# Top-16 expert rows gathered in U and V pairs, each row weighted at once, in a fused two-block network on one core

## The chip, the core and the metric

The kernel runs on one core of a Trainium2 chip. Its engines are TensorE (PE, with its weight loads as PEld), VectorE (DVE), ScalarE (ACT), GpSimd (POOL) and the DMA queues; SyncE (SP) issues the plain loads. The metric is the device time of one execution in microseconds (us), lower is better. Before the change it is 1356.82 us, the median of 3 runs (1354.72 to 1361.79).

## The reference

The program computes two network blocks on 16 meta tokens and 256 real tokens of width 1024. The first block ends in a retrieval of single-neuron experts, and this is the part that the change touches:

```python
s1 = einsum('thd,hkd->thk', q[:, :, 0], sub_keys1)      # 8 heads, 128 keys a side
s2 = einsum('thd,hkd->thk', q[:, :, 1], sub_keys2)
v1, i1 = top_k(s1, 16);  v2, i2 = top_k(s2, 16)
cand = v1[..., :, None] + v2[..., None, :]              # 256 sums
sc, pos = top_k(cand, 16)
eidx = take_along_axis(i1 * 128 + i2, pos)              # 16 of 16384 experts for each head and token
gates = softmax(sc)
act = gelu(einsum('nkd,nd->nk', expert_u[eidx], x))     # a dot product with 1024 numbers for each
y = einsum('nk,nkd->nd', gates * act, expert_v[eidx])   # and a weighted sum of 1024-wide rows
```

For each of the 256 tokens 8 x 16 rows of `expert_u` and 8 x 16 rows of `expert_v` are read, 4 KB each in fp32: 268 MB in all. After it come a norm, the second block's norm, its input projection (`w_in_2`), windowed attention beside a gated recurrence, and a feed-forward layer.

## The kernel before, in words

A token sits on a partition, so the 256 real tokens are two tiles of 128. A **unit** is one tile and one head: 16 units, in the order tile 0 with heads 0 to 7, then tile 1. For a unit, one **gather** is an indirect DMA by POOL which fetches the k-th expert row of all 128 tokens: 128 rows of 4 KB, 512 KB. There are 16 gathers of U and 16 of V in a unit, 512 in all, issued at L476 (`gather_u`) and L486 (`gather_v`). U rows land in a ring of eight buffers in `wblk[2]`, `wblk[3]`, V rows in a ring of eight in `wblk[4]`, `wblk[5]`. Before this stage `wblk[2]` and `wblk[3]` hold `w_out` and `wblk[4]`, `wblk[5]` hold the query weights `w_peer_q`, so the U ring is free when the mixer's output product is done (`mix_made`) and the V ring when the last head's queries are (`pq_made` 8, PE L1725).

The engines each follow their own written order; semaphores bind them:

- **DVE** runs `route(u)` (L1145 to L1210): the two top-16 lists of the sub-keys, 256 sums, the top 16 of these, and the expert numbers `uidx`. It is one block of some 35 small instructions. Then `unit_dots` (L1229): 16 instructions that each multiply a landed U row by the token (`hn2`) and sum, 1024 numbers on each partition. In a unit's turn, `route(u+2)` comes first, then the 16 dot products of unit u+1. `unit_weights` (L1237) multiplies gates by activations for a whole unit, and L1258 adds the unit's result from PSUM to `h`.
- **ACT** makes `gelu` of a unit's 16 dots at once (L738), then sixteen 128 x 128 diagonal matrices `diag` with the weights (L748), and the softmax exponentials (L718).
- **PE** multiplies each diagonal matrix by its V row (L1744): two halves of 512 columns, summed over the 16 rows of the unit in one of two PSUM pairs.
- **POOL** alternates: `gather_u(u+1, k)`, `gather_v(u, k)`. U therefore runs a unit ahead of V: 16 U gathers stand alone at the start, and 16 V gathers alone at the end. A gather of U waits for the dot product that frees its buffer, a gather of V for the PE step that frees its own.

After the last V row come the last sum (L1258), the final norm and the second block's norm of tile 1 (L1286 to L1305), six transposed pieces split into two fp32r parts each (L935, L775, L1280), and then the first product of the second block (PE L1772). While the last V rows are summed, eight of the second block's weight chunks are split into their two parts by ACT (L769) and DVE (L1273).

Of the kernel before, what the change touches and what calls it, by code (L numbers as in the profile page):

```python
# [12 lines left out]
P = 128  # L13
# [18 lines left out]
PASSES = UNITS // 2  # L32
A_PASSES = PASSES // REAL + 1

# [5 lines left out]
ROUTE_STEPS = 19  # L40
V_PRIME = 16
# [84 lines left out]
def two_blocks_kernel(nc, x, meta1, meta2, cols, rows, w_in, w_gate, w_out, w_peer_q, keys, expert_u,  # L126
# [7 lines left out]
    with ExitStack() as ctx:  # L134
# [94 lines left out]
        score = at(8, [UNITS + 1, 2 * NKEYS])  # L229
        scoref = at(8, [(UNITS + 1) * 2 * NKEYS])  # L230
        keyT = at(42, [HEADS, NKEYS])
        diag = at(34, [TOPK, P])
        cur = at(46, [2, 256])
# [16 lines left out]
        uidx = small2[:, 0:32].bitcast(U32).rearrange("p (a b) -> p a b", a=2)  # L250
        vidx = small2[:, 192:224].bitcast(U32).rearrange("p (a b) -> p a b", a=2)
        dots = small2[:, 32:64].rearrange("p (a b) -> p a b", a=2)
        gate = small2[:, 64:96].rearrange("p (a b) -> p a b", a=2)
        ggel = small2[:, 96:128].rearrange("p (a b) -> p a b", a=2)
        gw = small2[:, 128:160].rearrange("p (a b) -> p a b", a=2)
        ex16 = small2[:, 160:176]
        iota16 = small2[:, 176:192]
# [6 lines left out]
        uT = at(28.5, [KD, TOK])  # L264
        q2T = at(37, [4, SEQ])
        k2T = at(41, [TOK])
        v2 = at(42.25, [3, KVH, P])
# [36 lines left out]
        def w2_high(m):  # L304
            b, s = W2_CHUNKS[m][1:]
            return wblk_r[b][:, s * KD * P:(s + 1) * KD * P].rearrange("p (k n) -> p k n", k=KD)

        uTh = wblk_r[4][:, KD * P:KD * P + KD * TOK].rearrange("p (k n) -> p k n", k=KD)
        uTl = at(28.5, [KD, TOK], R32)
# [119 lines left out]
        def _(pool):  # L429
# [41 lines left out]
            def gather_u(u, p, k):  # L471
                s = k % RING

                pool.wait_ge(S("u_used"), u * TOPK + k + 1)
                pool.sem_inc(S("gather_turn"), 1)
                nc.gpsimd.indirect_dma_start(  # L476
                    out=uring[s], out_offset=None, in_=expert_u,
                    in_offset=bass.IndirectOffsetOnAxis(ap=uidx[:, p, k:k + 1], axis=0),
                ).then_inc(S(f"u_row{s}"), 16)

            def gather_v(u, p, k):
                s = k % RING

                pool.wait_ge(S("v_used"), u * TOPK + k + 1 + V_PRIME - RING)
                pool.sem_inc(S("gather_turn"), 1)
                nc.gpsimd.indirect_dma_start(  # L486
                    out=vring[s], out_offset=None, in_=expert_v,
                    in_offset=bass.IndirectOffsetOnAxis(ap=vidx[:, p, k:k + 1], axis=0),
                ).then_inc(S(f"v_row{s}"), 16)

            def gather_pass(b, last):
                for p in range(2):
                    u = b * 2 + p

                    ahead = not (last and p == 1)
                    if ahead:
                        pool.wait_ge(S("uidx_ready"), u + 2)
                    pool.wait_ge(S("vidx_ready"), u + 1)
                    for k in range(TOPK):
                        if ahead:  # L500
                            gather_u(u + 1, 1 - p, k)
                        gather_v(u, p, k)

            pool.wait_ge(S("mix_made"), REAL)
            pool.wait_ge(S("uidx_ready"), 1)
            for k in range(TOPK):
                gather_u(0, 0, k)
            pool.wait_ge(S("pq_made"), HEADS)
            with pool.Fori(0, PASSES - 1) as b:
                gather_pass(b, False)  # L510
            gather_pass(PASSES - 1, True)


# [22 lines left out]
        def _(act):  # L536
# [171 lines left out]
            def unit_scores(u, p):  # L708

                if not isinstance(u, int) or u >= 2:  # L710
                    act.wait_ge(S("cur_used"), u - 1)
                nc.scalar.activation(cur[:, p, :], scoref[:, bass.ds(u * 256, 256)], ACT.Copy)\
                    .then_inc(S("cur_ready"), 1)

# [6 lines left out]
            for c in range(1, HEADS + 1):  # L721
                if c < HEADS:
                    queries_out(c)
                scores_out(c - 1)
                if c <= 2:

                    act.wait_ge(S("score_ready"), REAL * (c - 1) + 1)
                    unit_scores(c - 1, c - 1)
                if c == 4:
                    gate_exps(0)  # L730


            act.wait_ge(S("score_ready"), UNITS)
            act.wait_ge(S("hn2T_ready"), 5)

            def gelu_dots(u, p):
                act.wait_ge(S("u_used"), (u + 1) * TOPK + RING)
                nc.scalar.activation(ggel[:, p, :], dots[:, p, :], ACT.Gelu).then_inc(S("gelu_ready"), 1)  # L738

            def weights_pass(b, last):  # L740
                for p in range(2):
                    u = b * 2 + p

                    act.wait_ge(S("gw_ready"), u + 1)
                    for k in range(TOPK):

                        act.wait_ge(S("v_used"), u * TOPK + k + 1)
                        nc.scalar.activation(diag[:, k, :], ident[:, :], ACT.Copy, scale=gw[:, p, k:k + 1])\  # L748
                            .then_inc(S("diag_ready"), 1)
                    if not last:  # L750

# [1197 lines left out]
```

## Time and profile before

| what | value |
|---|---|
| median of 3 runs | 1356.82 us (1354.72 to 1361.79) |
| span of the profiled execution, first to last instruction | 1345.8 us |
| median of the runs less that span | 11.0 us |
| PE busy | 1041.7 us, 77% of the span |
| DVE busy | 742.1 us, 55% |
| POOL busy | 599.6 us, 45% |
| ACT busy | 370.3 us, 28% |
| DMA moved | 340.80 MB, 268.73 MB of it by POOL's queue |

The page lists no time of its own for the profiled execution beside its span; it is read here as the span plus what lies around it, 11.0 us by the median. A group's row gives the engine, the operation, what it writes and reads, how often it runs, its busy time in us and the mean of one in ns, and then the idle time of the engine just before those instructions with what ended it. The gathering stage runs from 270.9 us to some 1027 us of the span: more than half of the kernel.

### The profile page before, as it was taken

Reading aid. Unit: us, or ns where it says so; the run is one execution under the profiler, and the core shown is the slowest. Engines: PE = TensorE matmul, PEld = TensorE weight load, DVE = VectorE, ACT = ScalarE, POOL = GpSimd, SP = SyncE. Lnnn points to the kernel's source line nnn. Section 1 sums busy time; section 2 is a strip of 40 time slices with the busy share of each in tenths; the row PEclk is TensorE's granted clock in tenths of the full one; section 3 lists DMA queues with packets and bytes.
Section 4 is the critical chain, followed back from the end, with each engine's and each line's share of the span. In section 5 each row is a group of like instructions: output and inputs, shape, how many; then the busy total and the mean of one; then the engine's idle time right before and its main releaser. Section 6 shows DMA issues by size and latency. Waiting matters only on the chain.

```text
span 1345.8 us, 13456 instructions
## 1 busy us (share of the span) xinstructions
PE 1041.7 (77%) x3960; PEld 614.1 (46%) x3960; DVE 742.1 (55%) x1592; ACT 370.3 (28%) x784; POOL 599.6 (45%) x569
## 2 busy tenths in 40 slices
PE   5989997846667766666666577676787989799997
PEld 5777773632222222222222122222234964788995
DVE  5332304477557755675667477557454583656643
ACT  5254321122211221122022122201134271444532
POOL 0000000067787777877777777777773000000000
PEclk8987687878999999999999989999998989899998
DMA  9301307079999999999999989999993152155530
GB/s 363 126 1 60 128 0 296 1 249 342 385 330 373 400 377 354 353 368 362 360 364 381 340 317 379 375 365 354 382 369 115 63 217 96 64 187 188 187 125 32
DMA packets 104185, 340.80 MB, mean 253 GB/s; under 512 B 10080, under 2 KB 10096, under 8 KB 104016
## 3 DMA queue, kind: packets, MB, share of 16 engines
q0 software_dynamic: 73856, 268.73, 53.7%
q1 hardware_dynamic: 30288, 71.55, 14.6%
q8 instruction: 22, 0.36, 0.1%
q14 instruction: 19, 0.16, 0.0%
HBM read 339.20 MB, written 1.05 MB: 253 GB/s over the span
## 4 chain that ended last, share of the span: by engine, by line
PE 46%; DMA 23%; issue 12%; POOL 10%; DVE 7%; ACT 2%; POOLq 0%; SPq 0%; DVEq 0%; ACTq 0%
DMA wblk<-in_expert_v,small 18%; PE banks L1573 13%; PE banks L1744 9%; PE banks L1558 7%; PE banks L1886 7%; POOL wblk L476 5%; POOL wblk L486 5%; DMA wblk<-in_expert_u,small 4%; PE banks L1772 3%; PE banks L1843 2%; PE banks L1701 2%; DVE wblk L1229 2%; PE banks L1725 1%; PE banks L1522 1%; PE banks L1775 1%
## 5 line engine op out<-in xcount | busy, mean ns | idle before, releaser
L1744 PE MATMUL banks<-wblk,area 128*128 128x512 f32 x1024 | 504.2, 619 | 236.5 <-DMA wblk<-in_expert_v,small 226.1
L1744 PEld LDWEIGHTS banks<-wblk,area 128*128 128x128 f32 x1024 | 178.1, 192 | 562.0 <-issue 469.1
L1229 DVE SCALAR_TENSOR_TENSOR wblk<-wblk,area 128x1024 f32<-128x1024 f32 x256 | 306.4, 1224 | 206.9 <-DMA wblk<-in_expert_u,small 206.9
L476 POOL DMA_INDIRECT wblk<-in_expert_u,small x256 | 291.9, 1140 | 154.1 <-DVE small L1208 67.9
L486 POOL DMA_INDIRECT wblk<-in_expert_v,small x256 | 289.1, 1129 | 79.5 <-issue 59.7
L738 ACT ACTIVATE small<-small 128x16 f32<-128x16 f32 x16 | 3.4, 215 | 524.1 <-DVE wblk L1229 524.1
L1886 PE MATMUL banks<-area_r 128*128 128x256 f32 x512 | 93.6, 286 | 2.2 <-DVE area_r L1459 2.2
L1573 PE MATMUL banks<-wblk_r,area_r 128*128 128x512 f32 x384 | 87.8, 389 | 0.0
L449 POOL TENSOR_SCALAR_AFFINE_SELECT wblk<-wblk 128x128 f32<-128x128 f32 x32 | 8.6, 294 | 170.0 <-DVE wblk L1006 132.8
L1886 PEld LDWEIGHTS banks<-area_r 128*128 128x128 f32 x512 | 81.1, 194 | 2.8 <-DVE area_r L1459 2.6
L1573 PEld LDWEIGHTS banks<-wblk_r,area_r 128*128 128x128 f32 x384 | 71.8, 188 | 14.7
L748 ACT ACTIVATE area<-ident,small 128x128 f32<-128x128 f32 x256 | 76.5, 387 | 5.8 <-DVE small L1237 5.8
L1886 PE MATMUL banks<-area_r,wblk_r 128*128 128x256 f32 x256 | 73.0, 285 | 0.0
L1573 PE MATMUL banks<-area 64*128 64x128 f32 (+7 forms) x248 | 48.9, 380 | 4.2 <-DVE area L1028 1.8
L1558 PE MATMUL banks<-area_r,wblk_r 128*128 128x256 f32 (+1 forms) x288 | 46.3, 331 | 6.4 <-DVE area_r L954 4.3
L1886 PEld LDWEIGHTS banks<-area_r,wblk_r 128*128 128x128 f32 x256 | 49.7, 194 | 0.0
L1558 PEld LDWEIGHTS banks<-area_r,wblk_r 128*128 128x128 f32 x288 | 44.8, 235 | 7.8 <-DVE area_r L954 4.4
L1558 PE MATMUL banks<-wblk_r,area_r 128*128 128x512 f32 (+1 forms) x192 | 48.2, 413 | 0.0
L1522 PE MATMUL banks<-ident,area 128*128 128x128 f32 (+1 forms) x96 | 18.3, 353 | 34.4 <-DVE area L929 11.1
L1441 DVE TENSOR_TENSOR wblk_r<-wblk,wblk_r 128x1024 fp32r<-128x1024 f32 x32 | 38.5, 1223 | 9.8 <-ACT wblk_r L855 9.8
L1573 PEld LDWEIGHTS banks<-area 64*128 64x128 f32 (+2 forms) x248 | 36.7, 234 | 15.2 <-issue 7.8
L1494 DVE TENSOR_TENSOR area<-area 128x256 f32<-128x256 f32 x32 | 13.6, 425 | 54.2 <-ACT area L896 54.2
(265 smaller groups left out, 1216.0 us busy)
## 6 DMA issues: line engine op xcount, KB each, us to landing
wblk<-in_w_ff SPq DMA_DIRECT2D x16, 2048.0 KB, 8.8
wblk<-in_w_in SPq DMA_DIRECT2D x8, 2048.0 KB, 11.2
wblk<-in_w_out SPq DMA_DIRECT2D x4, 2048.0 KB, 7.8
wblk<-in_w_peer_q SPq DMA_DIRECT2D x2, 2048.0 KB, 10.2
wblk<-in_expert_u,small POOLq DMA_INDIRECT x256, 6.1
wblk<-in_expert_v,small POOLq DMA_INDIRECT x256, 6.1
area<-in_w_in SPq DMA_DIRECT2D x1, 3072.0 KB, 14.9
row<-in_rows SPq DMA_DIRECT2D x1, 2564.0 KB, 21.6
```

The source lines that it names most:

```text
L476: nc.gpsimd.indirect_dma_start(out=uring[s], out_offset=None, in_=expert_u, in_offset=bass.IndirectOffsetOnAxis(ap=uidx[:, p, k:k + 1], ax ...
L486: nc.gpsimd.indirect_dma_start(out=vring[s], out_offset=None, in_=expert_v, in_offset=bass.IndirectOffsetOnAxis(ap=vidx[:, p, k:k + 1], ax ...
L748: nc.scalar.activation(diag[:, k, :], ident[:, :], ACT.Copy, scale=gw[:, p, k:k + 1])\
L1229: nc.vector.scalar_tensor_tensor(out=uring[s], in0=uring[s], scalar=1.0, in1=hn2[:, tile, :], op0=ALU.mult, op1=ALU.mult, accum_out=dots[: ...
L1441: nc.vector.tensor_tensor(ff_low(stage, c), ff_low(stage, c, F32), ff_high(stage, c), ALU.subtract).then_inc(S("w_split"), 1)
L1522: ins = nc.tensor.transpose(ps(b)[:, k * P:k * P + n], src[:, c * P:c * P + P], ident[0:n, 0:n])
L1558: ins = nc.tensor.matmul(out_, w, x_, start=(k == 0 and i == 0), stop=(k == KD - 1 and i == 2))
L1573: return nc.tensor.matmul(o, a, b, start=start, stop=stop, skip_group_check=True)
L1701: ins = nc.tensor.matmul(ps(2 * t + i), mixT[:, k, t * P:t * P + P], w_slice(2 + i, 0, W_COLS)[:, k, :], start=(k == 0), stop=(k == KD - 1))
L1744: ins = nc.tensor.matmul(pairs[p][:, 512 * half:512 * half + 512], diag[:, k, :], vring[s][:, 512 * half:512 * half + 512], start=(k == 0) ...
L1772: ins = nc.tensor.matmul(b[:, 0:n], w[:, k, :], x_, start=(k == 0 and i == 0), stop=(k == KD - 1 and i == 2))
L1886: ins = nc.tensor.matmul(ps(c)[:, 0:SEQ], w[:, k, :], x_[:, k, :], start=(k == 0 and n == 0), stop=(k == KD - 1 and n == 2))
```

## The change

The unit stays, but what is done in it changes:

- **Gathers.** POOL gathers U row r and V row r right after each other (`gather`), r counting the 256 rows of all units. There is no U lead of a unit. The first gather waits for `mix_made`, `pq_made` 8 and the first `uidx`. `uidx` has three buffers instead of two, and the copy `vidx` is gone.
- **Weights.** For each row ACT makes `gelu` of one column of dots, multiplies it by its gate and builds the diagonal matrix, in a ring of four (`DIAGS`) instead of sixteen.
- **Routing.** `route` becomes 16 pieces (`route_step(u, n)`), one after each dot product: after dot product k of unit u comes piece k of unit u+2. Unit 0's dots carry two pieces each, for units 1 and 2. Scores are read where they lie, without ACT's copy `cur`.
- **Sums.** PE sums all 128 rows of a tile (8 heads x 16) in one PSUM pair; L1258's 16 additions become 2.
- **Around it.** The loops over units are written out. Tile 0's final norm, the constants of the recurrence and the meta tokens' norm are placed between dot products. Of the second block's weight chunks, 2 are split during the last unit and 6 after the last sum, where 8 were split before it; some buffers of the second block move.

```diff
+            def gather(u, k):
+                r = u * TOPK + k
+                if r >= RING:
+                    pool.wait_ge(S("dot_ready"), r + 1 - RING)
+                nc.gpsimd.indirect_dma_start(out=uring[r % RING], ..., in_=expert_u, ...uidx[:, u % 3, k:k + 1]...)
+                if r >= RING:
+                    pool.wait_ge(S("row_used"), r + 1 - RING)
+                nc.gpsimd.indirect_dma_start(out=vring[r % RING], ..., in_=expert_v, ...)
...
+            pool.wait_ge(S("pq_made"), HEADS)
+            for u in range(UNITS):
+                pool.wait_ge(S("uidx_ready"), u + 1)
+                for k in range(TOPK):
+                    gather(u, k)
...
+            def row_weight(u, k):
+                r, p = u * TOPK + k, u % 2
+                act.wait_ge(S("dot_ready"), r + 1)
+                link(nc.scalar.activation(ggel[:, p, k:k + 1], dots[:, p, k:k + 1], ACT.Gelu))
+                link(nc.scalar.activation(gw[:, p, k:k + 1], ggel[:, p, k:k + 1], ACT.Copy, scale=gate[:, u % 3, k:k + 1]))
+                if r >= DIAGS:
+                    act.wait_ge(S("row_used"), r + 1 - DIAGS)
+                nc.scalar.activation(diag[:, r % DIAGS, :], ident[:, :], ACT.Copy, scale=gw[:, p, k:k + 1])\
+                    .then_inc(S("diag_ready"), 1)
...
+            for n in range(16):
+                route_step(0, n)
+            for u in range(UNITS):
+                for k in range(TOPK):
+                    dot(u, k)
+                    if u == 0:
+                        route_step(1 + k // 8, 2 * (k % 8))
+                        route_step(1 + k // 8, 2 * (k % 8) + 1)
+                    elif u < UNITS - 2:
+                        route_step(u + 2, k)
...
+            add_experts(1)
+            final_norm(1)
+            uT_lows(range(4))
+            normed3(1, h[:, 1, :], P)
+            w2_lows(range(W2_EARLY, 4))
+            turned3(range(4, 6))
+            uT_lows(range(4, 6))
+            w2_lows(range(4, 8))
...
+            for r in range(ALL_ROWS):
+                t = r // TILE_ROWS
+                pe.wait_ge(S("diag_ready"), r + 1)
+                pe.wait_ge(S(f"v_row{r % RING}"), (r // RING + 1) * 16)
+                for half in range(2):
+                    ins = nc.tensor.matmul(pairs[t][:, 512 * half:512 * half + 512], diag[:, r % DIAGS, :],
+                                           vring[r % RING][:, 512 * half:512 * half + 512],
+                                           start=(r % TILE_ROWS == 0), stop=(r % TILE_ROWS == TILE_ROWS - 1))
+                ins.then_inc(S("row_used"), 1)
```

How the order moves on DVE, at the end of a unit's routing. Before, the end of `route(u+2)` and the first dot products (`L1229`) of unit u+1:

```order
L1201 TENSOR_TENSOR area<-small 128x512 [waits route_step]
L1152 REGISTER_ALU
L1204 TENSOR_TENSOR area<-area,small 128x512 [waits route_step]
L1152 REGISTER_ALU
L1206 TENSOR_REDUCE small<-area 128x32 [waits route_step]
L1152 REGISTER_ALU
L1208 SCALAR_TENSOR_TENSOR small<-small 128x16 [waits route_step]
L1228 ISA
L1229 SCALAR_TENSOR_TENSOR wblk,small<-wblk,area 128x1024 [waits u_row0]
L1229 SCALAR_TENSOR_TENSOR wblk,small<-wblk,area 128x1024 [waits u_row1]
L1229 SCALAR_TENSOR_TENSOR wblk,small<-wblk,area 128x1024 [waits u_row2]
```

The same place of the routing now (the dot products are `L1191`, the large routing operations `L1168` and `L1174`):

```order
L1165 CAST small<-small 128x32 [waits route_step]
L1191 SCALAR_TENSOR_TENSOR wblk,small<-wblk,area 128x1024 [waits u_row4]
L1168 TENSOR_TENSOR area<-small 128x512 [waits route_step]
L1191 SCALAR_TENSOR_TENSOR wblk,small<-wblk,area 128x1024 [waits u_row5]
L1174 TENSOR_TENSOR area<-area,small 128x512 [waits sc_ready,route_step]
L1191 SCALAR_TENSOR_TENSOR wblk,small<-wblk,area 128x1024 [waits u_row6]
```

A dot product, which waits for its landed row, now stands between any two pieces of routing.

POOL at the start of the gathering, before (15 more U gathers alone, then the loop with both):

```order
L476 DMA wblk<-in_expert_u,small 128x1024 [waits u_used,mix_made,uidx_ready]
L476 DMA wblk<-in_expert_u,small 128x1024 [waits u_used] x15
L509 UNCONDITIONAL_BRANCH [waits pq_made]
L509 ISA
L498 REGISTER_ALU [waits uidx_ready]
L474 ISA [waits vidx_ready]
L476 DMA wblk<-in_expert_u,small 128x1024 [waits u_used]
L484 ISA
L486 DMA wblk<-in_expert_v,small 128x1024 [waits v_used]
```

And now, where U is `L475` and V is `L481`:

```order
L475 DMA wblk<-in_expert_u,small 128x1024 [waits uidx_ready,pq_made,mix_made]
L481 DMA wblk<-in_expert_v,small 128x1024
L475 DMA wblk<-in_expert_u,small 128x1024
L481 DMA wblk<-in_expert_v,small 128x1024
L475 DMA wblk<-in_expert_u,small 128x1024
```

The first U gather now waits for `pq_made` too, which before only the first V gather did.

## Rows read from the trace of the kernel before

**Rows 1.** The page: span, granted clock of PE and DMA rate in 40 slices.
```profile
span 1345.8 us, 13456 instructions
...
PEclk8987687878999999999999989999998989899998
...
GB/s 363 126 1 60 128 0 296 1 249 342 385 330 373 400 377 354 353 368 362 360 364 381 340 317 379 375 365 354 382 369 115 63 217 96 64 187 188 187 125 32
```
**Rows 2.** Windows: us, busy (x instructions) by engine, granted clock, DMA share, GB/s.
```profile
354.00:366.00 12.00, 9.29 (x20) 3.09 (x18) 8.98 (x35) 8.05 (x21) 8.95 (x11) 1.00 1.03 410
425.00:444.00 19.00, 15.58 (x30) 5.09 (x29) 9.78 (x15) 0.00 (x0) 14.38 (x16) 0.94 1.02 408
958.00:991.00 33.00, 23.07 (x48) 8.13 (x48) 14.89 (x27) 0.37 (x2) 25.99 (x24) 1.00 1.00 380
378.00:399.00 21.00, 12.44 (x26) 4.07 (x24) 8.61 (x14) 0.00 (x0) 17.03 (x14) 1.00 0.91 325
271.00:1017.60 746.60, 509.79 (x1095) 186.03 (x1094) 470.66 (x1115) 151.66 (x387) 580.92 (x512) 0.97 0.96 358
```
**Rows 3.** U gathers (L476): durations in ns min/median/max; issue to landing.
```profile
L476 POOL DMA_INDIRECT wblk<-in_expert_u,small x256: 933/938/1990, 270.9 to 990.1; - x128
...
DMA to landing us min/median/max: 4.3/6.1/7.7
```
**Rows 4.** Waits: who waited for whom, us in total, times, longest us.
```profile
DVE wblk L1229 <- DMA wblk<-in_expert_u,small: 206.9, 127, 3.4
...
POOL wblk L486 <- issue: 59.7, 191, 1.7
...
POOL wblk L476 <- PE banks L1744: 15.6, 41, 3.4
POOL wblk L476 <- DVE wblk L1229: 5.6, 1, 5.6
```
**Rows 5.** Timeline at two gathers: start us, us, engine, line [idle before <-releaser].
```profile
384.55 1.23 DVE L1229 SCALAR_TENSOR_TENSOR wblk<-wblk,area 128x1024 f32<-128x1024 f32 x1 [2.28 <-DMA wblk<-in_expert_u,small]
384.62 1.97 POOL L476 DMA_INDIRECT wblk<-in_expert_u,small  x1 [0.30 <-issue]
...
955.32 1.22 DVE L1258 TENSOR_TENSOR h<-h,banks 128x1024 f32<-128x1024 f32 x1 [1.76 <-PE banks L1744]
955.37 0.94 POOL L486 DMA_INDIRECT wblk<-in_expert_v,small  x1 [0.30 <-PE banks L1744]
```
**Rows 6.** Timeline at the start of the gathering.
```profile
269.81 0.17 DVE L1208 SCALAR_TENSOR_TENSOR small<-small 128x16 uint32<-128x16 f32 x1
270.93 1.19 POOL L476 DMA_INDIRECT wblk<-in_expert_u,small  x1 [67.88 <-DVE small L1208]
...
274.33 0.19 ACT L718 ACTIVATION_READ_ACCUMULATOR small<-small 128x1 f32 x1
...
280.84 3.72 PE L1725 MATMUL banks<-area,wblk 128*128 128x256 f32 x16
```
**Rows 7.** Timeline from the last gather to the second block's first product.
```profile
1016.41 1.20 POOL L486 DMA_INDIRECT wblk<-in_expert_v,small  x1 [0.31 <-issue]
...
1017.75 9.18 PE L1744 MATMUL banks<-wblk,area 128*128 128x512 f32 x21
...
1026.96 1.22 DVE L1258 TENSOR_TENSOR h<-h,banks 128x1024 f32<-128x1024 f32 x1 [7.30 <-PE banks L1744]
...
1037.90 0.60 PE L1772 MATMUL banks<-wblk_r 128*128 128x272 f32 x1 [2.17 <-DVE area_r L1280]
```
**Rows 8.** Groups by line: busy us, mean ns | idle before.
```profile
L1229 DVE SCALAR_TENSOR_TENSOR wblk<-wblk,area 128x1024 f32<-128x1024 f32 x256 | 306.4, 1224 | 206.9 <-DMA wblk<-in_expert_u,small 206.9
...
L748 ACT ACTIVATE area<-ident,small 128x128 f32<-128x128 f32 x256 | 76.5, 387 | 5.8 <-DVE small L1237 5.8
...
L1201 DVE TENSOR_TENSOR area<-small 128x512 f32<-128x512 f32 x16 | 11.6, 724 | 0.6
...
L1273 DVE TENSOR_TENSOR wblk_r<-wblk,wblk_r 128x1024 fp32r<-128x1024 f32 x8 | 9.3, 1217 | 3.0 <-ACT wblk_r L769 3.0
...
L738 ACT ACTIVATE small<-small 128x16 f32<-128x16 f32 x16 | 3.4, 215 | 524.1 <-DVE wblk L1229 524.1
```

More of the change, by code:

```diff
@@ L31 @@
 UNITS = REAL * HEADS
-PASSES = UNITS // 2
-A_PASSES = PASSES // REAL + 1
+ALL_ROWS = UNITS * TOPK
+TILE_ROWS = HEADS * TOPK
+DIAGS = 4
 RMS_N1, RMS_N2, RMS_PF = 0, 3, 14
@@ L39 @@
 N3_ORDER = (0, 2, 1)
-ROUTE_STEPS = 19
-V_PRIME = 16
+ROUTE_TICKS = 21
+W2_EARLY = 2
 ATT, KVH = 8, 2
@@ L481, in gather_v @@
[L481 to L485, printed above, removed]
-                nc.gpsimd.indirect_dma_start(
[L487 to L502, printed above, removed]
+                    out=uring[r % RING], out_offset=None, in_=expert_u,
@@ L724, in _ @@
                 scores_out(c - 1)
-                if c <= 2:
-                    act.wait_ge(S("score_ready"), REAL * (c - 1) + 1)
-                    unit_scores(c - 1, c - 1)
                 if c == 4:
                     gate_exps(0)
[L733 to L750, printed above, removed]
-                        unit_scores(u + 3, 1 - p)
-                        gate_exps(u + 2)
-                    if not (last and p == 1):
-                        gelu_dots(u + 1, 1 - p)
-            unit_scores(2, 0)
-            gate_exps(1)
-            gelu_dots(0, 0)
+            def row_weight(u, k):
[7 more added lines that the diff above has]
+                    .then_inc(S("diag_ready"), 1)
             def root(src, n, dump, a, b):
@@ L805, in _ @@
+            sum_root(1)
+            uT_highs(range(4))
+            final_root(1)
+            w2_highs(range(W2_EARLY, 4))
             uT_highs(range(4, 6))
-            w2_highs(range(8, 10))
+            w2_highs(range(4, 10))
             act.wait_ge(S("proj2_made"), 4)
@@ new lines, in dot, with add_experts @@
+            def dot(u, k):
+                r = u * TOPK + k
+                dve.wait_ge(S(f"u_row{r % RING}"), (r // RING + 1) * 16)
+                nc.vector.scalar_tensor_tensor(
+                    out=uring[r % RING], in0=uring[r % RING], scalar=1.0, in1=hn2[:, u // HEADS, :],
+                    op0=ALU.mult, op1=ALU.mult, accum_out=dots[:, u % 2, k:k + 1]).then_inc(S("dot_ready"), 1)
+            def add_experts(t):
+                dve.wait_ge(S("row_used"), TILE_ROWS * (t + 1))
+                nc.vector.tensor_tensor(h[:, t, :], h[:, t, :], pairs[t][:, :], ALU.add).then_inc(S("y_added"), 1)
@@ L1289, in tile_norms @@
                     .then_inc(S("hf_ready"), 1)
-                if t == 1:
-                    uT_lows(range(4))
-                normed3(t, h[:, t, :], P)
             def turned3(js):
@@ L1734, in _, with turn3 @@
             pe.wait_ge(S("score_ready"), UNITS)
[L1735 to L1749 removed]
+            def turn3(j):
                 t = N3_ORDER[j // 2]
```

342 lines of the change are left out of this document (154 added, 188 removed).

## The prediction

> **What bounds the kernel now.** I read the 40 slices first [rows 1]: from about 300 to 1020 us the DMA rate stays between 317 and 400 GB/s, so more than half of the span is the gathering, and the rate wanders. The windows tell why [rows 2]. In two of them the DMA moves 408 and 410 GB/s with a share of 1.02 and 1.03: that is the best rate seen, one pair of gathers (2 x 524,288 bytes) in 1.0486 MB / 408 = 2.57 us. In 378 to 399 us it is 325 GB/s. Yet the DMA's share reads 0.91 to 1.03 everywhere, so the share alone does not tell the bound; POOL does. It issues 512 gathers in the 746.6 us from 271.0 to 1017.6, with 580.92 us busy. A gather takes 938 ns at the median and up to 1990 [rows 3], and each is preceded by 0.30 us [rows 5]. So the smallest run is 512 x (0.938 + 0.30) = 634 us. The rest is 580.92 - 512 x 0.938 = 100.6 us in which gathers are stretched, and some 10 us of true waits: 5.6 once for DVE, 3.4 once for PE, 1.7 once [rows 4], each less 0.3. POOL is hence never idle for long, and what stretches it is worth 100 us.
>
> The timeline shows what stretches it [rows 5]. The gather at 384.62 starts while a dot product runs (384.55 to 385.78) and ends at 386.59, 0.81 us after it: 1.97 us instead of 0.94. The gather at 955.37 starts 0.05 us after L1258 began, which reads `h` and PSUM, and takes 0.94. So a dot product, which reads two SBUF operands, holds back a gather that starts inside it by up to 1.03 us, and L1258 doesn't. DVE meanwhile waits for U rows 127 times, 206.9 us [rows 4]: it follows the gathers. The loop is: gather, landing 6.1 us later at the median [rows 3], dot product of 1.22 us, which may sit on a later gather's start.
>
> **The change, part by part.** I write T for POOL's time for one U, V pair in the long run of 256.
>
> Start. The first gather came at 270.93, 0.95 us after L1208 ended at 269.98. Now it waits for `pq_made` 8, the end of the last L1725 at 280.84 + 3.72 = 284.56 [rows 6]; `uidx` needs the exponentials of unit 0, done at 274.52, and is earlier. With the same 0.95 it starts at 285.5: 14.6 us late. PE and ACT did the queries and scores in those us anyway; nothing else moves.
>
> The 256 pairs. None of the U-only and V-only parts saves a gather: 512 remain. POOL's waits of 10 us go, since nothing comes close to a ring's length: a U buffer is held 6.1 + 1.3 us, a V buffer some 10, against 8 T of at least 20 us. What decides is T = 2 x (0.938 + 0.30) + stretch = 2.48 + stretch. Before, DVE did a unit's routing in 10 us with few two-operand instructions (gathers unstretched), then up to 9 dot products back to back, then 7 that waited for their rows. Now each row has exactly one dot product that waits for its row, and 0.6 us of routing behind it. The trace has such stretches. Lower bound of T: 425 to 444 us, 408 GB/s, 2.57 us, where the DMA is full and takes over as the bound. Nearest: 958 to 991 us, where no routing is left, every dot waits for its row and U and V still alternate: 24 gathers in 33 us, T = 2.75, and 380 GB/s gives 2.76. Mean over all waiting dots: 206.9/127 + 1.23 = 2.86. Upper: 378 to 399 us, 14 gathers in 21 us is 3.0, 325 GB/s is 3.2. I take 2.75, since the stretch is the only one like the changed kernel; the others follow a burst of back-to-back dots, which empties the DMA queue. The routing's own two-operand instructions are short (724 ns and less, three large ones in a unit [rows 8]), 9% of the dots' time; for the collisions with them I add 4 us (0 to 6).
>
> The rows of the trace show 408 to 410 GB/s over 12 and 19 us [rows 2], so no lower ceiling binds at 2.57. The Trainium skill (DMA: Bandwidth & Descriptors, section "Where 436 GB/s comes from") says that from HBM to SBUF some 358 GB/s per core bind; by that the stage could not be shortened at all, and it is a rival below. By that rule 268.4 MB would take 750 us.
>
> Weights by row. ACT does gelu (215 ns), the product (about the same) and the diagonal (387 ns) [rows 8] with two semaphore hops: 1.3 us for a row of T = 2.75, and twice a unit a table load of 1.3. It has half its time free, and the V row lands 1.24 us after the U row, so the diagonal is late by at most 1.5 us, which the V ring covers. It costs nothing but at the last row. PE needs 9.18 us for 21 matmuls, four to a row [rows 7], that is 1.75 to 1.95 us a row, as before. The granted clock is mostly at the upper level (0.97 over the stage), and PE's share doesn't change. Were it at the lower level for the first rows, the 8 buffers would still cover it. The 14 removed L1258 are 17 us of DVE that nobody waited for: nothing.
>
> Last gather to last sum. Before 1026.96 - 1016.41 = 10.55 us: V rows landed every 1.24 us and PE fell behind. Now landing, dot, weights and PE follow each other: from the U gather 6.1 + 1.3 + 1.2 + 2.0 = 10.6, from the V gather 9.4.
>
> After the last sum. Two more splits (2 x 1.22 us [rows 8]) stand between the second norm and the last transposed pieces, and their ACT halves. Before the way to L1772 was 1037.90 - 1026.96 = 10.94 us, with 1.2 us of DVE idle that takes one of them: +1.2. The four later ones run beside the first products.
>
> Sum. The last V gather starts at 285.5 + 256 T - 1.5 + 4; the sum follows 9.4 later, and the rest is +1.2. Against 1026.96: 297.4 + 256 T + 1.2 - 1026.96 = 256 T - 728.4. With T = 2.75 it is -24.4. Its own execution goes from 1345.8 to 1321.4 us of span; with the 11.0 us that the median has above the span, 1332.4. What differs by 0.5% (6.8 us) or less I call the same, about what a measurement can tell: T from 2.82 to 2.87.
>
> **The rivals.**
> (a) The steady flow keeps the DMA queue full, as in 425 to 444 us, and T stays 2.57 (657.9 us): -70.5, 1286. For it: there are no bursts of dots that starve the queue. Against: in 958 to 991 nothing disturbed it and it did not settle there; POOL gains at most 0.09 us a pair on the DMA.
> (b) No change: T is the mean of all waiting dots, 2.86: +3.8, 1361. For it: it is the mean of 127.
> (c) Slower: every dot falls on a gather's start, as at 384.62, with T = 3.0: +39.6, 1396. The place is POOL, the price 1.03 us for a full hit, and it decides from 0.39 us of stretch a pair (T 2.87). For it: 378 to 399 us kept this phase for several rows, and all 256 dots can collide now, where before some were covered by routing. Against: the two windows above.
> (d) The whole stage's 358 GB/s is a ceiling of the transfer: T = 1.0486/358 = 2.93, +21.7, 1378. This is the time that the skill's rule would give. 408 GB/s in 19 us speaks against it.
> (e) The rows wait for ACT: two hops and three instructions would have to take over 2.75 us; at the durations above they don't.
>
> **How the numbers follow.** Forecast (T 2.65 to 2.82, 1306 to 1350): 0.50. (a) and between: 0.19. (b): 0.13. (c) 0.14 and (d) 0.04 are slower. (e) is within (c). So faster 0.69, same 0.13, slower 0.18. The range reaches down to (a), 1286, and up to T = 2.93, 1378.
>
> **What would show it.** The first gather at 285 to 286 us. POOL's busy time in the gathering divided by 512: 1.07 to 1.10 us for the forecast, near 0.98 for (a), above 1.14 for (c). The stage's GB/s near 380; (a) shows 408, (d) 358. Waits of POOL for dots or rows near zero; DVE waits for U rows some 230 times or more. From last V gather to last sum 9.4 us, from there to the first product 12.1. The forecast is wrong if gathers are still stretched as before, if POOL waits for PE or ACT, or if the DMA share is 1 at a rate below 400 with short gathers.

## The result, and the profile after

| | before | after |
|---|---|---|
| median, measured on one chip | 1356.36 us (1354.72 to 1361.79, 4 runs) | 1286.17 us (1285.13 to 1289.36, 4 runs) |
| ratio to before, 95% interval | | 0.9505 [0.9472, 0.9537] |
| span of the profiled execution | 1345.8 us | 1285.1 us |

The kernel is 70 us faster by the medians and 61 us by the profiled spans. 24 us were forecast. The time is that of rival (a), 1286 us, the lower end of the range.

The page of the kernel after, first its span, clock and DMA rate in 40 slices, then its costliest groups in the stage (busy us, mean ns, idle before them and its releaser):

```profile
span 1285.1 us, 12299 instructions
...
PEclk8987767998999999999999999998997979999998
...
GB/s 360 152 1 1 196 1 235 76 1 345 410 407 409 408 408 406 408 406 409 405 409 384 380 409 409 410 405 404 409 336 1 66 262 66 114 182 180 182 130 33
...
L1694 PE MATMUL banks<-wblk,area 128*128 128x512 f32 x1024 | 517.8, 638 | 153.4 <-ACT area L710 151.4
L1191 DVE SCALAR_TENSOR_TENSOR wblk<-wblk,area 128x1024 f32<-128x1024 f32 x256 | 313.8, 1226 | 247.4 <-DMA wblk<-in_expert_u,small 247.4
...
L475 POOL DMA_INDIRECT wblk<-in_expert_u,small x256 | 262.9, 1027 | 161.9 <-PE banks L1671 84.1
L481 POOL DMA_INDIRECT wblk<-in_expert_v,small x256 | 246.1, 961 | 78.0 <-issue 74.1
```

Where the rate wandered between 317 and 400 GB/s [rows 1], it now stands at 404 to 410 in all full slices of the stage but two. The 512 gathers cost POOL 509.0 us. With 0.938 us [rows 3] for each, 28.7 us are stretch, where it was 100.6. PE now waits 151 us for ACT's diagonals, at no cost: a row's four matmuls, some 2 us, fit into its 2.56 us.

Windows of the same kernel (us, busy (x) of PE, PEld, DVE, ACT and POOL, granted clock, DMA share, GB/s):

```profile
285.00:300.00 15.00, 6.83 (x35) 4.77 (x34) 4.46 (x16) 4.86 (x13) 8.58 (x8) 0.73 0.57 198
300.00:680.00 380.00, 295.57 (x586) 104.62 (x584) 254.88 (x660) 164.37 (x482) 290.17 (x295) 0.97 1.02 406
684.00:727.00 43.00, 33.28 (x68) 12.44 (x66) 26.73 (x68) 20.24 (x54) 33.67 (x31) 0.95 0.99 376
727.00:940.00 213.00, 166.20 (x333) 59.88 (x334) 131.10 (x304) 96.28 (x278) 162.55 (x166) 0.97 1.02 406
```

For 380 and for 213 us the rate is 406 GB/s. Between them lie 43 us at 376, which is what before showed from 958 to 991 us [rows 2]. So the rows of the same kernel run at two paces, which I call two states. The timeline shows both (start us, length us):

```profile
500.50 0.94 POOL L481 DMA_INDIRECT wblk<-in_expert_v,small  x1 [0.30 <-issue]
500.71 1.23 DVE L1191 SCALAR_TENSOR_TENSOR wblk<-wblk,area 128x1024 f32<-128x1024 f32 x1 [0.65 <-DMA wblk<-in_expert_u,small]
501.74 1.00 POOL L475 DMA_INDIRECT wblk<-in_expert_u,small  x1 [0.31 <-issue]
503.04 0.94 POOL L481 DMA_INDIRECT wblk<-in_expert_v,small  x1 [0.30 <-issue]
503.28 1.23 DVE L1191 SCALAR_TENSOR_TENSOR wblk<-wblk,area 128x1024 f32<-128x1024 f32 x1 [1.11 <-DMA wblk<-in_expert_u,small]
504.29 1.03 POOL L475 DMA_INDIRECT wblk<-in_expert_u,small  x1 [0.31 <-issue]
...
681.98 1.00 POOL L475 DMA_INDIRECT wblk<-in_expert_u,small  x1 [0.30 <-issue]
682.63 1.28 DVE L1217 SCALAR_TENSOR_TENSOR h<-h,stat,row 128x1024 f32<-128x1024 f32 x1
683.28 1.44 POOL L481 DMA_INDIRECT wblk<-in_expert_v,small  x1 [0.30 <-issue]
683.83 1.22 DVE L1191 SCALAR_TENSOR_TENSOR wblk<-wblk,area 128x1024 f32<-128x1024 f32 x1
685.03 0.94 POOL L475 DMA_INDIRECT wblk<-in_expert_u,small  x1 [0.31 <-issue]
686.07 1.23 DVE L1191 SCALAR_TENSOR_TENSOR wblk<-wblk,area 128x1024 f32<-128x1024 f32 x1 [0.67 <-DMA wblk<-in_expert_u,small]
686.27 1.84 POOL L481 DMA_INDIRECT wblk<-in_expert_v,small  x1 [0.30 <-issue]
```

I call the first one **settled**. Every 2.56 us (2 x 524,288 bytes at 409.6 GB/s) a U row lands and its dot product starts. The V gather has begun 0.21 us before it and is not held. The next U gather begins 0.20 us before the dot's end (500.71 + 1.23 = 501.94) and ends 0.80 us after it, so it takes 1.00 us. This small hit holds the phase. Unhindered, POOL would need 2 x (0.94 + 0.30) = 2.48 us for a pair and would creep ahead of the landings; 0.06 to 0.09 us of hold in each pair brings it to the DMA's 2.56. That this is why the phase is stable is read from the rows; no run tested it by itself.

At 682.63 tile 0's final norm (L1217), which also reads two SBUF operands, runs between two dots. The V gather begun within it takes 1.44 us, the next dot starts late, and the V gather at 686.27 begins 0.20 us into a dot and takes 1.84. The phase is lost, and rows are 2.2 to 3.9 us apart until 727 us.

### The profile page after: what moved, and what is told of

Same layout as the page of the kernel before. It is cut to its first block, busy times and chain, and to the rows that moved or that the text cites. A ratio compares the mean times of both kernels' runs of the same rounds, so it can differ in the third digit from the quotient of the medians.

```text
span 1285.1 us, 12299 instructions
## 1 busy us (share of the span) xinstructions
PE 1062.3 (83%) x3960; PEld 626.1 (49%) x3960; DVE 707.1 (55%) x1545; ACT 524.7 (41%) x1271; POOL 528.7 (41%) x569
## 3 DMA queue, kind: packets, MB, share of 16 engines
HBM read 339.20 MB, written 1.05 MB: 265 GB/s over the span
## 4 chain that ended last, share of the span: by engine, by line
PE 46%; POOL 26%; issue 9%; DMA 7%; ACT 6%; DVE 6%; SPq 0%; DVEq 0%; POOLq 0%; ACTq 0%
PE banks L1519 13%; POOL wblk L481 13%; POOL wblk L475 13%; PE banks L1504 8%; PE banks L1834 7%; DMA wblk<-in_expert_u,small 6%; PE banks L1694 6%; PE banks L1720 3%; PE banks L1671 2%; PE banks L1791 2%; PE banks L1647 2%; ACT L705 1%; ACT L691 1%; DVE wblk L1191 1%; ACT area L710 1%
## 5 line engine op out<-in xcount | busy, mean ns | idle before, releaser
L1694 PE MATMUL banks<-wblk,area 128*128 128x512 f32 x1024 | 517.8, 638 | 153.4 <-ACT area L710 151.4
L1191 DVE SCALAR_TENSOR_TENSOR wblk<-wblk,area 128x1024 f32<-128x1024 f32 x256 | 313.8, 1226 | 247.4 <-DMA wblk<-in_expert_u,small 247.4
L1694 PEld LDWEIGHTS banks<-wblk,area 128*128 128x128 f32 x1024 | 185.0, 197 | 482.8 <-ACT area L710 319.9
L475 POOL DMA_INDIRECT wblk<-in_expert_u,small x256 | 262.9, 1027 | 161.9 <-PE banks L1671 84.1
L481 POOL DMA_INDIRECT wblk<-in_expert_v,small x256 | 246.1, 961 | 78.0 <-issue 74.1
L705 ACT ACTIVATE small<-small 128x1 f32<-128x1 f32 x256 | 51.8, 202 | 354.3 <-DVE wblk L1191 353.7
L710 ACT ACTIVATE area<-ident,small 128x128 f32<-128x128 f32 x256 | 102.8, 401 | 8.4
L706 ACT ACTIVATE small<-small 128x1 f32<-128x1 f32 x256 | 75.4, 295 | 8.3
L864 ACT ACTIVATE area<-banks 128x256 f32<-128x256 f32 x32 | 12.3, 383 | 84.1 <-PE banks L1834 84.1
```

The costliest lines, as they stand in the source:

```text
L475: nc.gpsimd.indirect_dma_start(out=uring[r % RING], out_offset=None, in_=expert_u, in_offset=bass.IndirectOffsetOnAxis(ap=uidx[:, u % 3, k ...
L481: nc.gpsimd.indirect_dma_start(out=vring[r % RING], out_offset=None, in_=expert_v, in_offset=bass.IndirectOffsetOnAxis(ap=uidx[:, u % 3, k ...
L705: link(nc.scalar.activation(ggel[:, p, k:k + 1], dots[:, p, k:k + 1], ACT.Gelu))
L706: link(nc.scalar.activation(gw[:, p, k:k + 1], ggel[:, p, k:k + 1], ACT.Copy, scale=gate[:, u % 3, k:k + 1]))
L710: nc.scalar.activation(diag[:, r % DIAGS, :], ident[:, :], ACT.Copy, scale=gw[:, p, k:k + 1])\
L1191: nc.vector.scalar_tensor_tensor(out=uring[r % RING], in0=uring[r % RING], scalar=1.0, in1=hn2[:, u // HEADS, :], op0=ALU.mult, op1=ALU.mu ...
```

## The experiments

Every kernel was timed beside before on its own chip. Before's median was 1349.05 to 1353.89 us in those rounds, so ratios are compared.

| kernel | median us | ratio [95%] |
|---|---|---|
| before, dots' token in PSUM | 1278.96 | 0.9471 [0.943, 0.9512] |
| after, dots' token in PSUM | 1280.26 | 0.9484 [0.9444, 0.9524] |
| after, routing in one block | 1349.57 | 1.0 [0.9955, 1.0044] |
| the same, token in PSUM | 1281.14 | 0.9489 [0.9449, 0.9529] |
| after, two blocks | 1341.85 | 0.989 [0.9828, 0.9952] |
| after, four blocks | 1350.71 | 0.9982 [0.9945, 1.0019] |
| after, eight blocks | 1289.84 | 0.9565 [0.95, 0.9629] |
| lead 0 (control) | 1302.74 | 0.9617 [0.9556, 0.9678] |
| lead 8 | 1295.49 | 0.9558 [0.9485, 0.963] |
| lead 8, token in PSUM | 1279.23 | 0.948 [0.9433, 0.9528] |
| after, ScalarE's exponentials earlier | 1294.07 | 0.9595 [0.9539, 0.9651] |
| after, tile 0's norm items later | 1308.45 | 0.9693 [0.9642, 0.9744] |

**One operand moved, nothing of the change made.** The kernel before, with the dots' second operand in PSUM, copied there once before the first dot.

```diff
-    in1=hn2[:, tile, :],
+    in1=banks2[tile][:, :],
...
+            for t in range(REAL):
+                link(nc.vector.tensor_copy(banks2[t][:, :], hn2[:, t, :]))
```

> The kernel before, with one edit: the dot products read the token from PSUM instead of SBUF (copied there once), so they have a single SBUF operand. Theory A (what kept the kernel before slow is that dot products hold back the gathers' issue: 100.6 us of stretch over 512 gathers): gathers take 0.94 us throughout, the DMA becomes the bound at 408 GB/s, the run of the gathers goes from 746 us to some 655 to 670, the time to 1275 to 1290 us. Rival B (the gain of the change comes from pairing U and V and from weighting each row at once; the stretch only fills time in which POOL would wait anyway): POOL waits for PE or DVE instead, the time stays within 1% of 1356.

Measured 1278.96 us, 72 us less than before's 1350.73 in the same rounds. Its page:

```profile
GB/s 359 157 1 1 197 1 224 89 115 310 410 409 406 410 410 409 410 410 409 410 409 408 409 341 410 410 410 410 409 282 1 67 263 66 125 181 178 177 130 33
...
L1229 DVE SCALAR_TENSOR_TENSOR wblk<-wblk,banks 128x1024 f32<-128x1024 f32 x256 | 303.4, 1218 | 138.0 <-DMA wblk<-in_expert_u,small 137.7
L486 POOL DMA_INDIRECT wblk<-in_expert_v,small x256 | 245.6, 959 | 83.0 <-issue 69.7
...
L476 POOL DMA_INDIRECT wblk<-in_expert_u,small x256 | 242.0, 945 | 174.5 <-DVE small L1208 69.5
```

The dots take as long as before, 1.22 us, and still come in bursts, but no longer hold a gather: means of 945 and 959 ns, and 406 to 410 GB/s in nearly all slices of the stage. So the stretch of the gathers was all that the change won back, and its other parts are not needed for that. The same edit on the kernel after, for 15 of its 16 units:

> The changed kernel with the dot products of 15 units reading the token from PSUM. Theory A: the stretch that is left (28.8 us over 512 gathers, most of it 0.07 us in each U gather) goes, but the DMA is already the bound at 2.56 us a pair, so only the unsettled stretches at the start and around 690 to 730 us gain: 5 to 12 us, 1274 to 1281. Rival B': dots still set the pace of a pair: 2.48 us a pair, 1258 to 1266.

Measured 1280.26 us, 6 us under the kernel after by the medians (the intervals overlap), with gathers of 950 and 939 ns and 409 GB/s from 300 to 940 us. The two kernels with PSUM dots can't be told apart (0.9471 and 0.9484, intervals overlap): pairing, weights by row and the tile's sum in PSUM are together worth nothing that could be measured.

**The pieces put back into one block.** Pairs, weights by row and sums by tile are kept. Two things move along with the pieces: ScalarE's exponentials stand behind row 0 instead of row 11, and VectorE waits for `row_used` before it overwrites a `uidx` buffer.

```diff
...
-    elif u < UNITS - 2:
-        route_step(u + 2, k)
+    elif 0 < u < UNITS - 2 and k == 0:
+        for n in range(16):
+            route_step(u + 2, n)
```

> The changed kernel with one part undone: the sixteen pieces of a unit's routing run in one block after the unit's first dot product instead of one after each. Pairs, weights by row and sums by tile stay. Theory A with the settling (a block of 10 us leaves 4 dot products to run back to back, which hold back gathers and empty the DMA queue; it takes longer than the rest of the unit to fill again): a pair goes from 2.59 back to 2.75 to 2.9 us, the time to 1325 to 1365. Rival B (pairing brought the gain): within 1% of 1286.

> The same with the routing in one block, and the dot products reading the token from PSUM. Theory A: what the block costs, it costs through held-back gathers, so this is as fast as the changed kernel with PSUM and routing spread, 1272 to 1285. If the block costs through something else (a row that waits for DVE, rings that run full), it stays as slow as the block alone.

Measured 1349.57 us: all of the gain is gone. With the token in PSUM and the same two moves, 1281.14 us: the block costs nothing by itself. The timeline of the kernel with one block, behind a block's end:

```profile
392.89 1.22 DVE L1193 SCALAR_TENSOR_TENSOR wblk<-wblk,area 128x1024 f32<-128x1024 f32 x1
392.95 1.97 POOL L481 DMA_INDIRECT wblk<-in_expert_v,small  x1 [0.31 <-issue]
394.04 1.22 DVE L1193 SCALAR_TENSOR_TENSOR wblk<-wblk,area 128x1024 f32<-128x1024 f32 x1
395.18 1.22 DVE L1193 SCALAR_TENSOR_TENSOR wblk<-wblk,area 128x1024 f32<-128x1024 f32 x1
395.23 1.98 POOL L475 DMA_INDIRECT wblk<-in_expert_u,small  x1 [0.30 <-issue]
396.33 1.22 DVE L1193 SCALAR_TENSOR_TENSOR wblk<-wblk,area 128x1024 f32<-128x1024 f32 x1
397.48 1.22 DVE L1193 SCALAR_TENSOR_TENSOR wblk<-wblk,area 128x1024 f32<-128x1024 f32 x1
397.52 1.99 POOL L481 DMA_INDIRECT wblk<-in_expert_v,small  x1 [0.30 <-issue]
```

Each of the three gathers meets the start of a dot and pays the full price of some 1.03 us. The same kernel with PSUM dots has, with the blocks in the same places:

```profile
L475 POOL DMA_INDIRECT wblk<-in_expert_u,small x256 | 242.3, 947 | 160.3 <-PE banks L1678 82.5
L481 POOL DMA_INDIRECT wblk<-in_expert_v,small x256 | 241.8, 944 | 95.2 <-issue 69.6
```

Four dots back to back are hence no harm of their own; only the second SBUF operand makes them one.

**How long a block may be.** The pieces in two, four and eight blocks in a unit. With two, the exponentials move to row 8; with four and eight they stay where the kernel after has them.

> The changed kernel with a unit's sixteen routing pieces in two blocks of eight, behind the unit's first and ninth dot (some 4.9 us each by half of the 9.8 us that the block of sixteen takes), one unit's pairing and weighting by row unchanged. Theory A (a late dot runs right behind another and holds back the next gather's issue; the DMA queue then has gaps): a block plus its dot is 6.1 us, 2.4 rows of 2.56 us, so two or three dots run back to back behind it, twice a unit; about half of what the one block cost each time, so 1315 to 1348 us. Theory B (pairing and weighting bring the gain, the pieces nothing): 1286. It tells how the loss goes with the length of a block.

> The changed kernel with a unit's sixteen routing pieces in four blocks of four, behind dots 1, 5, 9 and 13 (some 2.45 us each). Theory A: block plus dot is 3.7 us, over the row's 2.56 us by 1.1, so the next dot starts 1.1 us late and may or may not meet a gather's issue; the state with the DMA queue full should mostly hold: 1286 to 1305 us. If instead every break of the even spacing ends that state, 1335 to 1350. Theory B: 1286.

> The changed kernel with a unit's sixteen routing pieces in eight blocks of two, behind every second dot (1.2 us each on average; with the dot 2.45 us, just under the row's 2.56, where four pieces took 3.24 to 3.62 from dot to dot and ended the settled state once in four rows). Theory A2 (the settled state lasts as long as every dot starts when its row lands, so DVE must be done with dot and pieces within 2.56 us): the longer pairs of pieces break it once or twice a unit, the others don't; rows of 2.65 us in the mean, 1290 to 1325 us. If any change from the one-by-one order loses it all: 1340 to 1350. If only blocks over a row's time matter and no pair is over it: 1286.

Measured 1341.85, 1350.71 and 1289.84 us. Four blocks were my miss: I gave 1286 to 1305. From the dot ahead of a block to the next it takes 3.2 to 3.6 us in place of 2.56 for three of a unit's four blocks; the third is shorter, and at the settled pace the next dot comes after 2.57. What follows a late dot is, in the kernel with four blocks:

```profile
519.77 1.23 DVE L1193 SCALAR_TENSOR_TENSOR wblk<-wblk,area 128x1024 f32<-128x1024 f32 x1
519.89 1.92 POOL L481 DMA_INDIRECT wblk<-in_expert_v,small  x1 [0.30 <-issue]
522.12 0.94 POOL L475 DMA_INDIRECT wblk<-in_expert_u,small  x1 [0.30 <-issue]
```

The dot, 0.9 us late, meets the next gather's start. Its windows of the units with blocks and of a stretch behind the last block, and the same stretch of the kernel with two blocks:

```profile
300.00:936.00 636.00, 451.60 (x888) 158.56 (x887) 388.32 (x971) 250.92 (x734) 500.50 (x445) 0.97 0.98 366
936.00:976.00 40.00, 31.29 (x63) 11.33 (x62) 20.76 (x38) 22.32 (x59) 30.46 (x32) 0.96 1.02 409
```

```profile
932.00:976.00 44.00, 32.45 (x66) 11.80 (x65) 21.14 (x38) 22.52 (x59) 34.25 (x33) 0.96 0.99 379
```

Once no block disturbs it, the kernel with four settles at 409 GB/s. The kernel with two does not settle in 44 us, though nothing stands between its dots there but a few small instructions that the other has too: 379 GB/s, T = 1.0486 MB / 379 = 2.77 us. So being unsettled lasts on, and settling comes at a moment that differs from kernel to kernel.

The kernel with eight blocks lies 4 us above the kernel after (the intervals overlap), with 403 GB/s from 300 to 940 us. In its trace a dot with its pair of pieces keeps VectorE busy for at most 2.57 us, so that no pair is longer than a row's time, where theory A2 had the longer pairs break the flow. The run therefore doesn't tell A2, whose range begins at 1290, from the third outcome, 1286. What the two kernels show together is where the limit lies: VectorE's dot and pieces take up to 2.57 us with eight blocks, and the state holds; they take 3.3 to 3.7 us in three of the four blocks, and it is lost. Behind the last of a unit's four blocks, 12 times of 13 a gather began within 0.07 us of the late dot's start and took 1.97 us. That lateness would meet a gather's start so regularly I had not expected.

**Does the pair need one index?** U's gathers run eight rows ahead of V's, and the control with lead 0.

```diff
+    for r in range(ALL_ROWS + LEAD):
+        if r < ALL_ROWS:
+            if r % TOPK == 0:
+                pool.wait_ge(S("uidx_ready"), r // TOPK + 1)
+            gather(uring, r, expert_u, "dot_ready", "u_row")
+        if r == LEAD:
+            pool.wait_ge(S("pq_made"), HEADS)
+        if r >= LEAD:
+            gather(vring, r - LEAD, expert_v, "row_used", "v_row")
```

> Control for the next one: the changed kernel with a few small VectorE and ScalarE items moved to other rows and the first U gather no longer behind the shared experts' last product (V's first still is); U and V of one index still in pairs. Theory A and B both: within 4 us of the changed kernel, 1283 to 1290 us, rows 2.56 us apart.

> As the control, but U's gathers run eight rows ahead of V's, so that eight U rows are fetched before the banks are free, and V's row r is issued beside U's row r+8: no pair shares an index any more. Theory A: the index does not matter, each pair takes the 2.56 us of the DMA queue, and the queue starts about 10 us earlier (the first indices are there at 278.7 us, the first gather now starts at 289.2): 1270 to 1280 us. Theory B (pairs of one index are what makes it fast): rows longer than 2.6 us, 1300 us or more. A third way: the early start is lost again because eight dots in a row start it unsettled: 1284 to 1290.

Measured 1302.74 and 1295.49 us; both expectations missed. The control is no clean control: it is 17 us slower than the kernel after by the medians. Lead 8 is settled (2.56 us from row to row but for single jumps) from some 395 to 690 us and from 800 us on, with no two gathers of one index side by side, so theory B is out: a pair needs no common index. No run spreads the pieces in the kernel before, with U a whole unit ahead of V, so that spreading alone would do is not shown. The windows of lead 8 say what it lost:

```profile
300.00:680.00 380.00, 279.52 (x574) 96.89 (x573) 247.67 (x641) 146.03 (x472) 292.56 (x288) 1.00 1.01 396
680.00:830.00 150.00, 109.20 (x222) 38.21 (x223) 94.48 (x236) 62.11 (x192) 116.48 (x111) 0.99 1.00 386
830.00:940.00 110.00, 84.07 (x174) 29.16 (x173) 62.40 (x130) 47.35 (x146) 83.80 (x87) 1.00 1.03 409
```

It was unsettled at the start, as my third way had it, and again, for longer than the kernel after, behind tile 0's norm items.

> U's gathers eight rows ahead of V's, the first eight before the banks are free, and the dots' second operand in PSUM (but for the last unit). Theory A: no gather is held back, so rows stay at 2.56 us from start to end, and the DMA queue starts some 8 to 10 us earlier than in the changed kernel with PSUM dots (1280.3): 1268 to 1275 us. If the lead itself costs what the run with SBUF dots showed (1295 against 1286), and not through held-back gathers: 1280 to 1290 us.

Measured 1279.23 us, a miss of 4 us at the near end: no better than the kernels with PSUM dots and no lead. The stage holds 409 GB/s, and the first gather comes at 279.25 us, 7.5 us earlier than without the lead. The end gives it back (timeline of this kernel):

```profile
940.95 0.94 POOL L476 DMA_INDIRECT wblk<-in_expert_v,small  x1 [1.54 <-PE banks L1695]
...
948.80 7.13 PE L1695 MATMUL banks<-wblk,area 128*128 128x512 f32 x16
955.97 1.22 DVE L1198 TENSOR_TENSOR h<-h,banks 128x1024 f32<-128x1024 f32 x1 [6.84 <-PE banks L1695]
```

The last V gather waits 1.54 us for PE to free a buffer. The last V row lands at 950.1 us, 4.7 earlier than without the lead, but PE, at 1.8 us a row, has fallen behind the V rows and ends at 955.9. The last sum is 1.9 us earlier, which is within what a median tells. A lead moves the bound of the last rows from the DMA to PE.

**What made the control slow.** Two of its edits, each alone on the kernel after. (The control also starts U's first gather earlier and moves the recurrence's constants, the meta tokens' norm, the early weight splits and the first transposed pieces; these were not run alone.) First the row behind which ScalarE makes the exponentials (gate_exps):

```diff
-    if 1 <= u < UNITS - 2 and k == 11:
+    if 1 <= u < UNITS - 2 and k == 7:
```

> The changed kernel with one edit out of the control's: ScalarE's softmax exponentials for unit u+2 stand behind row 7 instead of row 11, so ScalarE waits there for VectorE's piece 9 (6.4 us, 13 times in the control) and weights, V sums and V buffers come some 2.5 rows late. Theory G (that wait reaches POOL through late V buffers, shifts its gathers against the dots and keeps the rows unsettled): 1295 to 1306 us, like the control's 1302.7. Theory I (the 16 buffers cover it, and the moved items of tile 0's norms are what costs): 1284 to 1290.

Then the row behind which VectorE makes tile 0's final norm (final_norm); its last sum (add_experts) and the second block's norm (normed3) moved likewise, by 6 and 11 rows:

```diff
...
-    if (u, k) == (HEADS + 1, 5):
+    if (u, k) == (HEADS + 1, 12):
...
```

> The changed kernel with the other edit: tile 0's last sum, its final norm and the second block's norm stand 6 to 11 rows later (units 8, 9 and 10). Theory I (where such a 1.3 us item falls decides how long the rows stay unsettled behind it): 1292 to 1306 us. Theory G: 1284 to 1290.

Measured 1294.07 and 1308.45 us. The exponentials cost 8 us by the medians, between my two theories. The kernel with moved items is 22 us slower than the kernel after, slower than I gave; from the control's loss it can't be told apart (0.9693 and 0.9617, the intervals overlap). But its loss is not all the items'. Windows from 300 to 400 us, first of the kernel after, then of the one with moved items:

```profile
300.00:400.00 100.00, 78.87 (x155) 28.17 (x154) 71.31 (x196) 43.05 (x126) 76.33 (x78) 0.95 1.02 403
300.00:400.00 100.00, 68.20 (x138) 23.96 (x137) 63.97 (x176) 39.46 (x114) 78.65 (x71) 0.98 0.97 361
```

Up to there the two programs are the same, since the items move in units 8 to 10. One execution was settled from 320 us on, the other only from 400, and 42 GB/s less over 100 us is some 10 us, of the 11.6 by which the profiled spans differ. How long the start stays unsettled thus differs without any edit to it, and what the items cost by themselves is not shown. What the trace does show behind them is more than a lost phase:

```profile
712.16 1.28 DVE L1217 SCALAR_TENSOR_TENSOR h<-h,stat,row 128x1024 f32<-128x1024 f32 x1
713.48 1.06 ACT L715 ACTIVATE area<-h 128x1024 f32<-128x1024 f32 x1 [12.85 <-DVE h L1217]
...
721.96 0.16 DVE L1180 RECIPROCAL small<-small 128x1 f32<-128x1 f32 x1 [4.88 <-ACT small L691]
```

ACT's half of the norm still stood behind row 8 and waited 12.85 us for L1217, now behind row 12; its weights stood still meanwhile, the exponentials came late, and DVE waited 4.88 us for them with the next dots queued behind. Only the one profiled execution shows this, and it ran 10 us faster than the median. What the other runs lost beyond it stays open, as does why the exponentials cost 8 us: ACT waits 13 times for 74 us there, POOL never more than 0.3 us at a time.

## Why the prediction was wrong

**The mechanism was right.** A dot with two SBUF operands holds back a gather begun within it until 0.81 us after its end. Of the 100.6 us of stretch one edit to one operand turned 72 us into time won; behind them the DMA's rate takes over as the bound.

**The step that failed is the choice of T.** I took T = 2.75 us from 958 to 991 us [rows 2] as "the only one like the changed kernel", and set the lower end, 2.57, aside as rival (a) since the stretch "did not settle there". From the first to the last gather (289.2 to 953.1 us) it took 663.9 us, so by the prediction's own sum T is (663.9 + 1.5) / 256 = 2.60, with the 4 us that I had added for the routing's collisions inside it. POOL's gathers took 0.994 us in the mean, where I had 0.98 for (a) and 1.07 to 1.10 for the forecast. The stretch was a fair sample of the unsettled state: the kernel with two blocks shows 2.77 behind its last block. It was only 24 gathers long, though, and that state lasts 44 us there with no block to disturb it. I read one short stretch as the flow's end state, when 425 to 444 us [rows 2] showed another. Two stretches with the same work and 380 and 408 GB/s mean two states. What to ask is then which one the changed kernel leaves less often. The pieces between the dots answer that: no dot starts late by more than the row has room for.

**The other terms**, on spans:

| | forecast | measured | difference |
|---|---|---|---|
| first gather | 285.5 | 289.2 | +3.7 |
| first to last gather | 706.5 | 663.9 | -42.6 |
| last V gather to last sum | 9.4 | 9.6 | +0.2 |
| last sum to first product | 12.1 | 13.0 | +0.9 |
| the rest of the kernel | | | +1.5 |
| change of span | -24.4 | -60.7 | -36.3 |

The end, of the kernel after:

```profile
953.11 0.94 POOL L481 DMA_INDIRECT wblk<-in_expert_v,small  x1 [0.30 <-issue]
...
962.69 1.22 DVE L1197 TENSOR_TENSOR h<-h,banks 128x1024 f32<-128x1024 f32 x1 [3.07 <-PE banks L1694]
...
965.11 1.28 ACT L716 ACT_TABLE_LOAD   x1
...
975.71 0.59 PE L1720 MATMUL banks<-wblk_r,area_r 128*128 128x272 f32 x1 [2.98 <-DVE area_r L1210]
```

- **Start.** The queries' products (L1671, `pq_made`) end at 288.25 us, not 284.56 [rows 6]; the wait for them was placed rightly and the stages before it ran later. Of the 3.7 us, 2.0 are there by 202 us. The rest came with a lower granted clock: 0.50, the lower of its two levels (1.2 GHz), from 210 to 220 us where it had been 0.71, and 0.72 from 255 to 260 where it had been 1.00. Why it was lower, no run tells.
- **Last rows.** 9.58 us for 9.4. The way from there to the first product grew by 2.1 us, of which I had 1.2 for the splits: the table load of 1.28 us at 965.11, between the last sum and the norm's root, was not in my sum.
- **Waits of POOL.** For PE 4.0 us in 13 pieces of 0.3 each; for dots none. As forecast.
- **Weights by row** cost nothing, as forecast. ACT is busy for less than half of the stage (96.28 of the 213 us from 727).
- **Rival (d).** 406 to 410 GB/s hold for hundreds of us, so 358 GB/s is no ceiling here, with one core at work. The Trainium skill (DMA: Bandwidth & Descriptors, section "Where 436 GB/s comes from") has the HBM side bind at about 358; the measured rate decides.
- **The base.** I set the span's surplus to 11.0 us. An execution's time is 1.8 us above its span (1286.88 and 1285.1), so before's profiled execution was some 9 us faster than its median. That the median came out at rival (a)'s very number, 1286, is luck and owes to this: by its own working (a) had a span change of 70.5 us, and 60.7 was measured.

## What to carry to other kernels

- Where VectorE works beside POOL's gathers, look at how many of its operands lie in SBUF before anything is rearranged. With the token in PSUM the kernel before was as fast as any other kernel here, by that edit alone.
- When two stretches of one trace run the same work at two rates, take them for two states and look for what leaves each. One short stretch is no measure of where a flow ends up.
- Small items between paced instructions may not be free: behind one of 1.3 us that reads two SBUF operands the flow was unsettled for some 45 us in the kernel after and some 110 us with lead 8. That it was the item's doing is read from the timeline, not tested alone. Moving one engine's half of a step without the other's half can stall both.
- A flow with two states has a time that varies without any edit. Before a slower kernel's loss is put down to its edit, look at the stretch where the edit can't act yet.

## What the runs showed of the hardware

A gather begun within a VectorE instruction with two SBUF operands ends some 0.81 us after that instruction, wherever in it the gather began: it takes 1.97 us at 392.95, 1.44 at 683.28 and 1.00 at 501.74. It is thus a hold, not a slowing, and costs up to 1.05 us (1.99 us at 397.52). The trace of the kernel after has some 240 gathers that began over 0.05 us behind the start of a 1.2 us instruction of this kind and over 0.15 us ahead of its end, and all but two of them end 0.79 to 0.82 us after it. Two gathers that began within its first 0.04 us were not held (0.94 us). With the dots' second operand in PSUM the dots hold nothing: means of 939 to 959 ns over 256 gathers. The routing's two-operand instructions still do: in the kernel after with PSUM dots, L1174 ran from 331.63 for 0.69 us, and the gather begun at 331.87 took 1.27. So does L1232, a TENSOR_SCALAR that reads one large SBUF operand and a column: it ran from 695.90 for 0.75 us, and the gather begun at 696.14 took 1.33. The reverse does not hold: a dot begun within a gather takes 1.23 us (500.71), as elsewhere.

The Trainium skill (SBUF — State Buffer, section "Who interferes with whom") says that a VectorE instruction with two inputs in SBUF contends with a GpSimd one that reads SBUF, and that one with at most one SBUF input, outside the modes that use both of VectorE's port pairs, doesn't. The runs agree for gathers, which read their indices there. It also has whichever starts first block the other: the trace shows that for the gather alone, not for the dot.

The DMA's best rate, 409 GB/s for gathered rows of 4 KB, held from 300 to 940 us in two kernels with PSUM dots. At that rate, about the best that any run here shows, 268.4 MB take 656 us. The gathering then leaves little to win: the kernel after takes 663.9 us from its first gather to its last, 8 us more.
